# Pooling projections ahead of the convolution's in a two-layer hybrid mixer step, with the early expert-row slots reordered

## The chip, the cores and the metric

One core of a Trainium2 chip runs the whole program. The metric is the device time of one execution in microseconds (us), lower is better. A run of this kernel is compared by its median.

## What is computed

Two layers (DEPTH = 2) over 128 prompt tokens and 512 latent tokens, model width 1024, all in float32. Each layer is a mixer and then an expert layer, both with a gated residual:

```python
def mixer(h, lp, l, ctx):
    z = h @ lp['w_in']
    zp, zn, zc, zd = z[..., :o1], z[..., o1:o2], z[..., o2:o3], z[..., o3:]
    y_pool = pool_branch(zp, lp['pool_w'], lp['pool_scale'])      # means over windows 2, 4, 8, 16 minus the input
    y_conv = conv_branch(zc, ...)                                 # u = a * sigmoid(b), 31 taps, layer norm, silu
    y_nat  = softmax_attend(...) if ctx is None else nat_latent(...)
    o_diff = diff_attend(...)                                     # q and k are rms-normed (and rotated for latents)
    out = merge_branches(h, (y_pool, y_nat, y_conv, y_diff), ...)

def peer_ffn(h, w_query, sub_keys, u_tab, v_tab):
    # per token 8 heads: top 16 of 128 keys twice, top 16 of their 256 sums -> 128 expert indices e, gates g
    act = gelu(einsum('thkd,td->thk', u_tab[e], h))
    return einsum('thk,thkd->td', g * act, v_tab[e])
```

The outputs are the prompt's and the latents' tokens and the prompt's keys and values of both layers.

## The kernel before

The program is written by hand, one instruction stream for each engine, with semaphores between them. Nothing is planned at run time: an engine does its work in the order of its code, and so a wait holds up everything behind it on that engine.

**Weights.** `ORDER` (lines 47 to 53) lists all 512 KB weight chunks in the order of use. SyncE loads them into a ring of six slots (`RING`), each load waiting until PE has used the chunk six places earlier. Within a layer the chunks of the input projection come first: `C_CONV` 8 chunks (cb0, ca0, cb1, ca1, ... cb3, ca3: the sigmoid half and the linear half of the convolution's input, by groups of 128 channels), then `C_POOL` 4 chunks (pl0 to pl3), then values (`C_V`), then queries and keys (`C_QK`). The host packs them in the same order in `kernel`.

**PSUM banks.** `latent_units` and `prompt_units` list the results that PE makes (the "units", named as their chunks) and give them banks 0 to 3 in turn; a unit may start when the one four places before it in that list has been taken out of its bank by its reader.

**The latent front** (the stage between the prompt's mixer and the latents' attention, once in each layer):
- PE (lines 2092 to 2134) projects cb0, ca0, ... ca3, pl0 to pl3, then dv0 to dv3 and nv0 to nv3, then 16 q/k units, each followed two units later by the transposes (line 2120) of a unit that DVE has normed. `project` is line 1896, the units with tokens on the output partitions are line 2088.
- ACT (lines 905 to 1000) applies the sigmoid to each cb (line 909), copies each pl into `yT` (line 912), copies dv, copies nv into `vst` and sends it to a scratch tensor in HBM (line 923, semaphores `vb_out`), then takes the squares and roots for the q/k norms.
- DVE (lines 1555 to 1640) first does the prompt's expert routing, `route`, in pieces: for each c from 0 to 3 it takes 36 steps of the generator (it has 70 for each half of the heads; a half ends with the indices in `peidx` and semaphore `p_idx`), then waits for ca{c} and multiplies it into `U` (line 1570). Then come the taps: 4 first ones (line 1582) and 120 further ones (line 1580) of 128 x 512 elements. Then, for each q/k unit, the norm (lines 1592 to 1623) and one of the 16 early expert rows of the prompt, a dot product (line 1450) and an addition (line 1460).
- POOL (lines 622 to 660) clears buffers, then for each of the four groups waits until pl{g} is copied and computes its window means (`pool_means`, lines 562 to 577; lines 635 and 638 around it). After that it gathers the first 16 of the prompt's 128 expert rows, each an indirect DMA (line 648) into one of three slots.

**The early rows' slots.** `prow0` holds three places of the arena, at 20096, 22144 and 24704, each 2048 long. The first lies over `vst` (20096 to 21120), the third over the prompt's scores, `pscores` (24704 to 26752), which `route` reads and overwrites. Row i goes to slot i % 3. Before the first gather POOL waits for the v rows' write-out and for the first half of the indices:

```python
                for i in range(2):
                    gp.wait_ge(vb_out[i], 32 * (l + 1))
                gp.wait_ge(p_idx, 2 * l + 1)
                for i in range(EARLY):
                    if i >= 3:
                        gp.wait_ge(p_acc, l * PAIRS + i - 2)
```

**The prompt's mixer** is a list of steps, `PSTEPS`, that PE, ACT and DVE each walk through; the `K_...` constants are step numbers. `K_CONV` = 4 to 11 are the eight convolution chunks, `K_POOL` = 12 to 15 the pooling chunks, `K_DV`, `K_NV`, `K_QK` the rest of the input projection, one chunk a step. From step `K_TAPS` on DVE does `TAPS` = 5 taps of 128 x 128 (line 1320) at each step, ahead of what else the step has for it (q/k reduce at line 1334 in steps 27, 31, 35 and 39). All 124 must be done before step `K_LNM` - 1 = 41. POOL pools pl0 to pl3 beside it (lines 598 to 607, again with `pool_means`) and then loads the prompt's sub-keys. In layer 0 this mixer runs alone at the start of the program. In layer 1 its steps are spread over the expert stretch of layer 0: `gather_of(k)` gives the gather at which step k is made.

**The experts of the latents** follow each layer's mixer: 512 indirect gathers (line 699) into eight slots, with a dot product, a weight and four matmuls for each.

Of the kernel before, what the change touches and what calls it, by code (L numbers as in the profile page):

```python
# [10 lines left out]
ACT = mybir.ActivationFunctionType  # L11
# [4 lines left out]
D = 1024  # L16
# [27 lines left out]
NADA, ADA_GROUPS = 48, 3  # L44
C_CONV, C_POOL, C_V, C_QK, C_MERGE, C_OUT, C_QUERY, NCH = 0, 8, 12, 20, 36, 84, 92, 108

# [40 lines left out]

K_RMS1, K_CONV, K_POOL, K_DV, K_NV, K_QK = 1, 4, 12, 16, 20, 24
K_LNM, K_PW, K_LNV, K_ATT = 42, 43, 44, 46
K_DR, K_MERGE, K_OUT, K_RMS2, K_QUERY, K_HN, PSTEPS = 59, 66, 98, 107, 110, 127, 129  # L90
K_TAPS, TAPS = K_POOL, 5
K_ADA = K_QK + 16
# [61 lines left out]
def latent_units(l):  # L154

    names = [("rms1", None)] * (l == 0)
    for c in range(4):
        names += [(f"cb{c}", C_CONV + 2 * c), (f"ca{c}", C_CONV + 2 * c + 1)]
    names += [(f"pl{g}", C_POOL + g) for g in range(4)]
    for i, b in enumerate(("dv", "nv")):  # L160
# [24 lines left out]
def prompt_units(l):  # L185

    names = [("rms1", None)]
    for c in range(4):
        names += [(f"cb{c}", C_CONV + 2 * c), (f"ca{c}", C_CONV + 2 * c + 1)]
    names += [(f"pl{g}", C_POOL + g) for g in range(4)]  # L190
    names += [("dv", C_V + 3), ("nv", C_V + 7), ("dq", C_QK + 3), ("dk", C_QK + 7), ("tdq", None), ("nq", C_QK + 11),
# [98 lines left out]
def backbone(nc, xT, cT, w, ada, small, rowg, lamrow, clay, poolw, subk, rope, edge, mask, bias, ckn, ckd,  # L290
             cvn, cvd, experts, y_prompt, y_sample, o_nk, o_nv, o_dk, o_dv):
    with ExitStack() as cx:
# [114 lines left out]
        prow = [at(arena, a, 2 * D) for a in (16512, 18560, 10368, 14464)]  # L407
        prow0 = [at(arena, a, 2 * D) for a in (20096, 22144, 24704)]
        yacc0, yacc = at(arena, 27392, D), at(arena, 22656, D)
# [128 lines left out]
        def _(gp):  # L538
# [81 lines left out]
            for l in range(DEPTH):  # L620
# [19 lines left out]

                for i in range(2):
                    gp.wait_ge(vb_out[i], 32 * (l + 1))
                gp.wait_ge(p_idx, 2 * l + 1)
                for i in range(EARLY):
                    if i >= 3:
                        gp.wait_ge(p_acc, l * PAIRS + i - 2)
                    pause(gp)
                    gp.indirect_dma_start(row_of(i), None, experts,
                                          bass.IndirectOffsetOnAxis(ap=peidx[:, i:i + 1], axis=0)).then_inc(p_row0[i % 3], 16)
# [59 lines left out]
        def _(act):  # L709
# [11 lines left out]
            def prompt_mixer(l):  # L721
# [4 lines left out]
                for k in range(PSTEPS):  # L726
# [3 lines left out]
                    if k == K_RMS1 + 2:  # L730
                        act.wait_ge(p_lamsum, l + 1)
                        act.activation(lam[:, 2:4], lam[:, 0:2], ACT.Exp).then_inc(p_lamexp, 1)
                    if K_CONV <= k < K_POOL and (k - K_CONV) % 2 == 0:
                        c = (k - K_CONV) // 2
                        wait_unit(act, u(f"cb{c}"))
                        if c >= 2:
                            wait_freed(act, u(f"ca{c - 2}"))
                        act.activation(psg[:, c % 2, :], bank(u(f"cb{c}"), P), ACT.Sigmoid).then_inc(free_of(u(f"cb{c}")), 1)
                    if K_POOL <= k < K_DV:
                        name = u(f"pl{k - K_POOL}")  # L740
                        wait_unit(act, name)
                        act.activation(pyT[:, k - K_POOL, :], bank(name, P), ACT.Copy).then_inc(free_of(name), 1)
# [158 lines left out]
            for l in range(DEPTH):  # L901
                def u(name):
                    return ("L", l, name)

                for c in range(4):
                    wait_unit(act, u(f"cb{c}"))
                    if c >= 2:
                        act.wait_ge(u_ready, 4 * l + c - 1)
                    act.activation(at(T, 512 + 512 * (c % 2), LAT), bank(u(f"cb{c}")), ACT.Sigmoid).then_inc(free_of(u(f"cb{c}")), 1)
                for g in range(4):  # L910
                    wait_unit(act, u(f"pl{g}"))
                    act.activation(yT[:, g, :], bank(u(f"pl{g}")), ACT.Copy).then_inc(free_of(u(f"pl{g}")), 1)
                for t in range(NL):
# [247 lines left out]
        def _(v):  # L1161
# [102 lines left out]
            def prompt_mixer(l):  # L1264
# [21 lines left out]
                for k in range(PSTEPS):  # L1286
# [18 lines left out]
                    if k == K_RMS1 + 3:  # L1305
                        v.wait_ge(p_lamexp, l + 1)
                        own.link(v.tensor_tensor(lam[:, 4:5], lam[:, 3:4], lam[:, 2:3], ALU.subtract))
                        own.link(v.tensor_tensor(lam[:, 4:5], lam[:, 4:5], cl[:, 0:1], ALU.subtract))
                    if K_CONV <= k < K_POOL and (k - K_CONV) % 2:
                        c = (k - K_CONV) // 2  # L1310
# [548 lines left out]
        def _(pe):  # L1859
# [53 lines left out]
            def prompt_mixer(l):  # L1913
# [7 lines left out]
                for k in range(PSTEPS):  # L1921
                    if k == K_RMS1:
                        pe.wait_ge(p_sq, 2 * l + 1)
                        sums(u("rms1"), P, [psq[:, d, :] for d in range(KD)])
                    if K_CONV <= k < K_POOL:
                        if k == K_CONV:
                            pe.wait_ge(p_h, 2 * l + 1)
                        c = (k - K_CONV) // 2
                        project(u(f"ca{c}" if (k - K_CONV) % 2 else f"cb{c}"), C_CONV + k - K_CONV, P, h_of)
                    if K_POOL <= k < K_DV:  # L1930
                        project(u(f"pl{k - K_POOL}"), C_POOL + k - K_POOL, P, h_of)
# [139 lines left out]
            for l in range(DEPTH):  # L2071
# [24 lines left out]
                def h_first(k):  # L2096
                    pe.wait_ge(h_ready, 24 * l + k + 1)
                    return h_in(k)

                for c in range(4):  # L2100
                    project(u(f"cb{c}"), C_CONV + 2 * c, 512, h_in if c else h_first)
                    project(u(f"ca{c}"), C_CONV + 2 * c + 1, 512, h_in)
                for g in range(4):
                    project(u(f"pl{g}"), C_POOL + g, 512, h_in)
                for i, name in enumerate(("dv", "nv")):
# [355 lines left out]
```

## Time and profile before

| | |
|---|---|
| median of 3 runs | 5036.49 us |
| lowest, highest | 5024.90, 5039.98 us |
| the profiled execution: its own time | 5034.44 us |
| its span in the trace | 5032.6 us |
| PE busy | 4011.1 us, 80% |
| DVE busy | 3393.3 us, 67% |
| ACT busy | 1668.6 us, 33% |
| POOL busy | 1633.8 us, 32% |
| mean granted TensorE clock | 0.856 of full |
| HBM traffic | 333 GB/s over the span |

Times in the trace count from the span's start. PE is TensorE's matmul side, DVE VectorE, ACT ScalarE, POOL GpSimd; L1580 is line 1580 of the kernel. The bracket at the end of a timeline row is the time that the engine stood idle before it, and what released it. A row with a count is a merged group: its second number is the time from the start of its first to the end of its last instruction, so that neighbours may overlap by a little. A busy share says how full an engine is and not whether anything waits for it; that is read from the chain of waits and from the idle times. In the twelve chunks of the latent front each chunk is 8 matmuls in the code and 16 in the trace.

### The profile page before, as it was taken

The page shows a single profiled execution, that of the slowest core. Times are in us where ns is not written, and L with a number is a line of the kernel's source. Part 1 is how long each engine was busy: PE and PEld are TensorE (multiplying, and loading weights), DVE is VectorE, ACT ScalarE, POOL GpSimd, SP SyncE. Part 2 cuts the span into 40 slices and gives each one's busy share as a digit, 9 for nine tenths or more (in the row PEclk, how much of TensorE's full clock was granted, in tenths as well). Part 3 has the DMA queues.
Part 4 walks back from the last instruction along what each step waited for, and adds up shares of the span by engine and source line. Part 5 has one row for each costly group of instructions (what it writes and reads, how often), then busy time and mean ns, then how long its engine had stood idle before and what let it go on. Part 6 is the DMA issues. An engine that isn't in the chain of part 4 may idle for free.

```text
span 5032.6 us, 55071 instructions
## 1 busy us (share of the span) xinstructions
PE 4011.1 (80%) x18548; PEld 1873.9 (37%) x18548; DVE 3393.3 (67%) x7296; ACT 1668.6 (33%) x4902; POOL 1633.8 (32%) x1593
## 2 busy tenths in 40 slices
PE   7999899998777766677767998999887866666666
PEld 4764465446433311134433445644553411111111
DVE  4259766777786676774454986777778767576544
ACT  1211643112233434643333045411223433333333
POOL 3004212221344454443333322222224433444332
PEclk9899999999888788888887998999888976766666
DMA  8852537998899999999998252399979999999998
GB/s 310 292 158 99 182 130 291 357 353 322 347 420 420 414 420 420 419 403 418 418 417 355 78 173 76 133 360 359 345 308 420 420 421 421 420 417 420 421 421 353
DMA packets 277146, 1677.79 MB, mean 333 GB/s; under 512 B 31808, under 2 KB 31856, under 8 KB 112384
## 3 DMA queue, kind: packets, MB, share of 16 engines
q0 software_dynamic: 190896, 1365.43, 67.0%
q1 hardware_dynamic: 82944, 302.03, 16.6%
q10 hardware_dynamic: 3024, 6.82, 0.3%
q8 instruction: 148, 2.42, 0.2%
q14 instruction: 134, 1.10, 0.1%
HBM read 1667.33 MB, written 6.82 MB: 333 GB/s over the span
## 4 chain that ended last, share of the span: by engine, by line
DMA 47%; PE 23%; DVE 18%; issue 5%; ACT 5%; POOL 1%; SPq 0%; DVEq 0%; POOLq 0%; ACTq 0%
DMA arena<-experts,bsb 36%; DMA arena<-experts,peidx 11%; PE ps L2329 5%; PE ps L1896 5%; DVE arena L1792 4%; DVE arena L1580 4%; PE ps L2088 2%; PE ps L2171 2%; DVE arena L1460 2%; PE ps L2193 2%; PE ps L2004 2%; DMA wring<-w 1%; PE ps L2210 1%; ACT T L1112 1%; POOL arena L699 1%
## 5 line engine op out<-in xcount | busy, mean ns | idle before, releaser
L2329 PE MATMUL ps<-arena,T 64*64 64x512 f32 x8192 | 1449.8, 799 | 814.9 <-ACT T L1112 813.5
L1792 DVE CUSTOM_DVE_ANT_0 arena<-arena,h_sb 128x1024 f32<-128x1024 f32 x1024 | 1256.5, 1227 | 973.2 <-DMA arena<-experts,bsb 970.5
L699 POOL DMA_INDIRECT arena<-experts,bsb x1024 | 1102.9, 1077 | 1729.3 <-PE ps L2329 1556.3
L2329 PEld LDWEIGHTS ps<-arena,T 64*64 64x64 f32 x8192 | 264.5, 159 | 1820.6 <-ACT T L1112 1724.9
L1108 ACT ACTIVATE bsb<-T 128x1 f32<-128x1 f32 x1024 | 207.0, 202 | 1548.4 <-DVE T L1792 1546.9
L1896 PE MATMUL ps<-h_sb,wring 128*128 128x256 f32 (+2 forms) x2304 | 544.7, 396 | 26.4 <-DVE h_sb L1544 12.4
L2230 PE MATMUL ps<-h_sb,wring 128*128 128x512 f32 x1024 | 454.1, 596 | 26.6 <-DVE arena L1717 24.4
L1896 PEld LDWEIGHTS ps<-h_sb,wring 128*128 128x128 f32 x2304 | 394.8, 206 | 212.9 <-issue 179.7
L682 POOL DMA_INDIRECT arena<-experts,peidx x224 | 231.3, 1033 | 658.1 <-DVE arena L1460 589.2
L1450 DVE CUSTOM_DVE_ANT_0 arena<-arena,h_sb 128x1024 f32<-128x1024 f32 x256 | 312.8, 1222 | 189.5 <-DMA arena<-experts,peidx 188.5
L1112 ACT ACTIVATE T<-pair,bsb 128x64 f32<-128x64 f32 x1024 | 355.9, 348 | 33.6
L2088 PE MATMUL ps<-wring,h_sb 128*128 128x512 f32 x768 | 336.8, 596 | 0.0
L1109 ACT ACTIVATE bsb<-bsb,T 128x1 f32<-128x1 f32 x1024 | 301.4, 294 | 33.2
L2230 PEld LDWEIGHTS ps<-h_sb,wring 128*128 128x128 f32 x1024 | 192.9, 190 | 281.4 <-issue 233.8
L1460 DVE SCALAR_TENSOR_TENSOR arena<-arena,T 128x1024 f32<-128x1024 f32 x224 | 286.7, 1280 | 0.8 <-ACT T L863 0.8
L862 ACT ACTIVATE T<-T 128x1 f32<-128x1 f32 x224 | 45.3, 202 | 604.5 <-DVE T L1450 604.5
L2235 PE MATMUL ps<-arena,wring 128*128 128x512 f32 x512 | 230.2, 592 | 0.0
L2088 PEld LDWEIGHTS ps<-wring,h_sb 128*128 128x128 f32 x768 | 145.3, 192 | 174.8 <-issue 174.8
L1580 DVE SCALAR_TENSOR_TENSOR arena<-arena,sm 128x512 f32<-128x512 f32 x240 | 186.0, 850 | 0.0
L1896 PE MATMUL ps<-arena,wring 128*128 128x256 f32 (+1 forms) x768 | 161.3, 369 | 25.3 <-DVEq L1723 24.5
L2171 PE MATMUL ps<-arena 64*128 64x128 f32 (+2 forms) x512 | 150.2, 429 | 18.0 <-ACT T L1003 15.8
L1896 PEld LDWEIGHTS ps<-arena,wring 128*128 128x128 f32 x768 | 135.8, 207 | 67.9 <-DVEq L1723 26.1
(335 smaller groups left out, 4304.0 us busy)
## 6 DMA issues: line engine op xcount, KB each, us to landing
wring<-w SPq DMA_DIRECT2D x576, 512.0 KB, 6.7
arena<-experts,bsb POOLq DMA_INDIRECT x1024, 16.2
bsb<-bias POOLq DMA_DIRECT2D x16, 512.0 KB, 4.0
arena<-subk POOLq DMA_DIRECT2D x4, 1024.0 KB, 9.0
arena<-experts,peidx POOLq DMA_INDIRECT x256, 8.1
arena<-v_scratch POOLq DMA_DIRECT2D x64, 64.0 KB, 2.1
x_sb<-xT POOLq DMA_DIRECT2D x1, 2048.0 KB, 9.4
v_scratch<-arena ACTq DMA_DIRECT2D x8, 256.0 KB, 2.0
```

The source lines that it names most:

```text
L699: gp.indirect_dma_start(rows[:, n % NS, :], None, experts, bass.IndirectOffsetOnAxis(ap=eidx[:, t % 2, i:i + 1], axis=0)).then_inc(row_in[ ...
L1109: own.link(act.activation(wcol[:, i:i + 1], gel[:, i:i + 1], ACT.Copy, scale=gate[:, t % 2, i:i + 1]))
L1112: act.activation(diag[:, n % ND, :], pair[:], ACT.Copy, scale=wcol[:, i:i + 1]).then_inc(diag_ok, 1)
L1450: v.tensor_tensor_reduce(e, e, htok(NL), 1.0, 0.0, ALU.mult, ALU.add, d).then_inc(p_dot, 1)
L1460: v.scalar_tensor_tensor(yacc0 if i < EARLY else yacc, row, weight_of(i), yacc0 if i <= EARLY else yacc, ALU.mult, ALU.add).then_inc(p_acc, 1)
L1580: op = v.scalar_tensor_tensor(acc[:, c, :], U[:, c, 1 + k:1 + k + LAT], S(col), acc[:, c, :], ALU.mult, ALU.add)
L1792: v.tensor_tensor_reduce(e, e, htok(t), 1.0, 0.0, ALU.mult, ALU.add, dots[:, t % 2, i:i + 1]).then_inc(dot, 1)
L1896: mm = pe.matmul(bank(key, cols), chunk_of(s, l, c)[:, k * P:(k + 1) * P], src(k), start=(k == 0), stop=(k == KD - 1))
L2088: mm = pe.matmul(bank(key), h_sb[:, t, k, :], chunk_of("L", l, c0 + q)[:, kk * 512:(kk + 1) * 512], start=(k == 0), stop=(k == KD - 1))
L2171: mm = pe.matmul(ps[:, b, start % 512:start % 512 + width], q, k, start=True, stop=True, skip_group_check=True)
L2230: mm = pe.matmul(ps[:, s % 2, :], chunk_of("L", l, c)[:, k * P:(k + 1) * P], h_in(k), start=(k == 0), stop=(k == KD - 1))
L2329: mm = pe.matmul(ps[64 * half:64 * half + 64, 6 + g, :], diag[tok, n % ND, :], rows[tok, n % NS, D + half * 512:D + (half + 1) * 512], sta ...
```

## The change

- The four pooling chunks come before the eight convolution chunks: in the weight stream, in the units' banks, and in the code of PE and ACT, for the latents and for the prompt. DVE's code for the latents is unchanged.
- In the prompt's steps `K_POOL` = 4, `K_CONV` = 8; the taps start at step 16 (`K_DV`) and not at 12.
- The early slots are taken in the order 22144, 24704, 20096. The first gather waits for the first half of the indices alone, the second also for the second half, the third also for the write-out of the v rows.

```diff
-C_CONV, C_POOL, C_V, C_QK, C_MERGE, C_OUT, C_QUERY, NCH = 0, 8, 12, 20, 36, 84, 92, 108
+C_POOL, C_CONV, C_V, C_QK, C_MERGE, C_OUT, C_QUERY, NCH = 0, 4, 12, 20, 36, 84, 92, 108
...
-K_RMS1, K_CONV, K_POOL, K_DV, K_NV, K_QK = 1, 4, 12, 16, 20, 24
+K_RMS1, K_POOL, K_CONV, K_DV, K_NV, K_QK = 1, 4, 8, 16, 20, 24
...
-K_TAPS, TAPS = K_POOL, 5
+K_TAPS, TAPS = K_DV, 5
...
 def latent_units(l):
     names = [("rms1", None)] * (l == 0)
+    names += [(f"pl{g}", C_POOL + g) for g in range(4)]
     for c in range(4):
         names += [(f"cb{c}", C_CONV + 2 * c), (f"ca{c}", C_CONV + 2 * c + 1)]
-    names += [(f"pl{g}", C_POOL + g) for g in range(4)]
...
 def prompt_units(l):
     names = [("rms1", None)]
+    names += [(f"pl{g}", C_POOL + g) for g in range(4)]
     for c in range(4):
         names += [(f"cb{c}", C_CONV + 2 * c), (f"ca{c}", C_CONV + 2 * c + 1)]
-    names += [(f"pl{g}", C_POOL + g) for g in range(4)]
...
-        prow0 = [at(arena, a, 2 * D) for a in (20096, 22144, 24704)]
+        prow0 = [at(arena, a, 2 * D) for a in (22144, 24704, 20096)]
...
-                for i in range(2):
-                    gp.wait_ge(vb_out[i], 32 * (l + 1))
                 gp.wait_ge(p_idx, 2 * l + 1)
                 for i in range(EARLY):
+                    if i == 1:
+                        gp.wait_ge(p_idx, 2 * (l + 1))
+                    if i == 2:
+                        for h in range(2):
+                            gp.wait_ge(vb_out[h], 32 * (l + 1))
                     if i >= 3:
                         gp.wait_ge(p_acc, l * PAIRS + i - 2)
...
+                for g in range(4):
+                    wait_unit(act, u(f"pl{g}"))
+                    act.activation(yT[:, g, :], bank(u(f"pl{g}")), ACT.Copy).then_inc(free_of(u(f"pl{g}")), 1)
                 for c in range(4):
                     wait_unit(act, u(f"cb{c}"))
...
-                for g in range(4):
-                    wait_unit(act, u(f"pl{g}"))
-                    act.activation(yT[:, g, :], bank(u(f"pl{g}")), ACT.Copy).then_inc(free_of(u(f"pl{g}")), 1)
...
+                for g in range(4):
+                    project(u(f"pl{g}"), C_POOL + g, 512, h_in if g else h_first)
                 for c in range(4):
-                    project(u(f"cb{c}"), C_CONV + 2 * c, 512, h_in if c else h_first)
+                    project(u(f"cb{c}"), C_CONV + 2 * c, 512, h_in)
                     project(u(f"ca{c}"), C_CONV + 2 * c + 1, 512, h_in)
-                for g in range(4):
-                    project(u(f"pl{g}"), C_POOL + g, 512, h_in)
```

The bounds of the prompt's `if K_CONV <= k < K_POOL` and `if K_POOL <= k < K_DV` tests on PE, ACT and DVE are changed to fit the new step numbers, PE's wait for the modulated rows moves to the first pooling step, and the host packs the pooling columns first.

## Rows read from the trace of the kernel before

**Rows 1.** The page, chain that ended last: shares of the span by engine
```profile
DMA 47%; PE 23%; DVE 18%; issue 5%; ACT 5%; POOL 1%; SPq 0%; DVEq 0%; POOLq 0%; ACTq 0%
```

**Rows 2.** Chain of waits, latent front of layer 0: start us, us, engine, tile, line
```profile
392.11 93.41 DVE arena L1580 x120
```

**Rows 3.** Timeline of PE there: start us, us, engine, line, out<-in, count, [idle before]
```profile
324.46 82.64 PE L1896 MATMUL ps<-h_sb,wring 128*128 128x512 f32 x192 [0.73 <-issue]
...
406.94 75.70 PE L2088 MATMUL ps<-wring,h_sb 128*128 128x512 f32 x176
...
492.59 1.12 PE L2120 MATMUL ps<-ident,T 128*128 128x128 f32 x4 [9.96 <-DVE T L1623]
...
493.50 8.29 PE L2088 MATMUL ps<-wring,h_sb 128*128 128x512 f32 x16
```

**Rows 4.** Timeline of DVE, the same front
```profile
333.68 0.28 DVE L1205 FIND_INDEX8 arena<-arena 128x8 uint32<-128x128 f32 x1
...
338.47 0.69 DVE L1570 TENSOR_TENSOR arena<-ps,T 128x512 f32<-128x512 f32 x1 [4.51 <-PE ps L1896]
...
358.94 0.67 DVE L1570 TENSOR_TENSOR arena<-ps,T 128x512 f32<-128x512 f32 x1
...
368.74 0.67 DVE L1570 TENSOR_TENSOR arena<-ps,T 128x512 f32<-128x512 f32 x1
...
389.09 0.68 DVE L1570 TENSOR_TENSOR arena<-ps,T 128x512 f32<-128x512 f32 x1
```

**Rows 5.** Latent front of layer 1: chain, chain, timeline of DVE
```profile
2769.83 15.42 PE ps L1896 x32
...
2840.35 92.46 DVE arena L1580 x120
...
2785.27 0.69 DVE L1570 TENSOR_TENSOR arena<-ps,T 128x512 f32<-128x512 f32 x1 [2.79 <-PE ps L1896]
```

**Rows 6.** Timeline of POOL, front of layer 0
```profile
387.27 0.61 POOL L635 COPY bsb<-arena 128x512 f32<-128x512 f32 x1 [57.99 <-ACT arena L912]
...
423.08 1.58 POOL L638 TENSOR_TENSOR arena<-bsb 128x512 f32<-128x512 f32 x1
...
468.09 18.37 POOL L648 DMA_INDIRECT arena<-experts,peidx  x1 [43.42 <-issue]
...
486.76 0.96 POOL L648 DMA_INDIRECT arena<-experts,peidx  x1 [0.30 <-issue]
```

**Rows 7.** Windows of line 1580: stretch us, DVE busy (count), clock, DMA share, GB/s
```profile
390.00:425.00 35.00, 32.97 (x29) 1.00 0.14 45
...
440.00:468.00 28.00, 28.00 (x43) 1.00 0.33 112
...
468.00:485.50 17.50, 17.50 (x27) 1.00 0.00 0
```

**Rows 8.** Timeline of DVE, first dot product of the early rows
```profile
492.46 1.22 DVE L1450 CUSTOM_DVE_ANT_0 arena<-arena,h_sb 128x1024 f32<-128x1024 f32 x1
```

**Rows 9.** Prompt's front, layer 0: three of the chain, three of DVE, one of POOL
```profile
40.17 24.21 PE ps L1896 x192
...
89.66 4.82 DVE arena L1320 x15
...
98.14 3.94 DVE arena L1320 x15
...
58.50 20.04 DVE L1320 SCALAR_TENSOR_TENSOR arena<-arena,sm 128x128 f32<-128x128 f32 x76
...
85.65 0.69 DVE L1334 TENSOR_REDUCE stp<-T 128x8 f32<-128x512 f32 x1 [7.11 <-ACT T L757]
...
108.81 0.69 DVE L1334 TENSOR_REDUCE stp<-T 128x8 f32<-128x512 f32 x1 [3.10 <-ACT T L757]
...
59.48 19.22 POOL L601 COPY arena<-arena 128x128 f32<-128x128 f32 x1 [42.54 <-ACT arena L742]
```

**Rows 10.** Windows of all engines in the experts of layer 0
```profile
1800.00:1840.00 40.00, 26.74 (x124) 6.93 (x124) 27.36 (x83) 11.85 (x42) 20.98 (x26) 0.92 1.01 419
```

More of the change, by code:

```diff
@@ L732, in prompt_mixer @@
                         act.activation(lam[:, 2:4], lam[:, 0:2], ACT.Exp).then_inc(p_lamexp, 1)
-                    if K_CONV <= k < K_POOL and (k - K_CONV) % 2 == 0:
+                    if K_CONV <= k < K_DV and (k - K_CONV) % 2 == 0:
                         c = (k - K_CONV) // 2
@@ L738, in prompt_mixer @@
                         act.activation(psg[:, c % 2, :], bank(u(f"cb{c}"), P), ACT.Sigmoid).then_inc(free_of(u(f"cb{c}")), 1)
-                    if K_POOL <= k < K_DV:
+                    if K_POOL <= k < K_CONV:
                         name = u(f"pl{k - K_POOL}")
@@ L1308, in prompt_mixer @@
                         own.link(v.tensor_tensor(lam[:, 4:5], lam[:, 4:5], cl[:, 0:1], ALU.subtract))
-                    if K_CONV <= k < K_POOL and (k - K_CONV) % 2:
+                    if K_CONV <= k < K_DV and (k - K_CONV) % 2:
                         c = (k - K_CONV) // 2
@@ L1924, in prompt_mixer @@
                         sums(u("rms1"), P, [psq[:, d, :] for d in range(KD)])
-                    if K_CONV <= k < K_POOL:
-                        if k == K_CONV:
-                            pe.wait_ge(p_h, 2 * l + 1)
+                    if k == K_POOL:
+                        pe.wait_ge(p_h, 2 * l + 1)
+                    if K_CONV <= k < K_DV:
                         c = (k - K_CONV) // 2
                         project(u(f"ca{c}" if (k - K_CONV) % 2 else f"cb{c}"), C_CONV + k - K_CONV, P, h_of)
-                    if K_POOL <= k < K_DV:
+                    if K_POOL <= k < K_CONV:
                         project(u(f"pl{k - K_POOL}"), C_POOL + k - K_POOL, P, h_of)
@@ L2381 @@
         ca, cb = _col_chunks(wi[:, 2048:2560]), _col_chunks(wi[:, 2560:3072])
+        parts.append(_col_chunks(wi[:, 0:512]))
         for c in range(4):
             parts += [cb[c:c + 1], ca[c:c + 1]]
-        parts.append(_col_chunks(wi[:, 0:512]))
         for s in (4096, 1536, 3072, 3584, 512, 1024):
```

## The prediction

> **What bounds the kernel now.** I read the page's chain by engine first, then the chain of waits of the two latent fronts, then each engine's timeline there. Over the whole run DMA holds 47% of the chain, PE 23% and DVE 18% [rows 1]: the expert stretches are bound by gathers, the parts between them by PE and DVE in turn. The change edits the two fronts of the latent mixers and the prompt's front, so those count.
>
> In the latent front of layer 0 the chain passes from PE to DVE when ca0 is done, at 338.47, and stays there through the 120 filter taps, 93.41 us, until 485.5 [rows 2]. PE runs ahead: 12 chunks in 82.64 us and 11 units in 75.70 us, without a gap, that is 6.87 us a chunk; then it has four units in the four banks, and sits idle 9.96 us until DVE has finished the first norm [rows 3]. So until the first transpose DVE sets the end and PE has slack. DVE itself does 36 routing steps until 333.96, waits 4.51 us for ca0, and then never waits again: ca0, ca1, ca2, ca3 are taken at 338.47, 358.94, 368.74 and 389.09, between them routing [rows 4]. Whatever delays ca0 beyond DVE's 36 steps delays the taps one for one.
>
> **The change part by part.**
>
> *Latent fronts: four pooling chunks ahead of cb0.* PE projects pl0 to pl3 first. DVE's code is not touched, it still does 36 routing steps and then waits for ca0, which is now the sixth chunk instead of the second. 4 x 6.87 = 27.5 us later: DVE takes ca0 at 366.0. Do the other three make it worse? ca1 is ready at 324.46 + 8 x 6.87 = 379.4 and wanted at 358.94 + 27.5 = 386.4; ca2 ready at 393.2, wanted 396.2; ca3 ready at 406.9, wanted 416.6. PE's bank claims are met too (ca2 needs ca0's bank, free at 367, wanted at 386). So the delay stays 27.5 us a front, 55.0 us for both: the front of layer 1 has the same shape, PE 15.42 us for two chunks and then DVE, which waits 2.79 us for ca0 [rows 5].
>
> *Pooling leaves the taps.* POOL's pooling runs today from 387.27 to 424.66 [rows 6], over the first taps. The taps in 390 to 425 are 29 in 32.97 us, 1.14 us each; without POOL they are 43 in 28.00 us, 0.652 us each [rows 7]. After the change pl0 is copied by about 332 (324.46 + 6.87 and a copy), and POOL works group after group as pl1 to pl3 arrive, until about 365 (by its present pace of 37.4 us for four groups it would be 369). DVE stands idle from 334 to 366, so almost nothing is beside it. Then 120 taps take 120 x 0.652 = 78.2 us instead of 93.41 and 92.46 [rows 2, 5]: 15.2 and 14.3 us back. Bounds: nothing back (the taps slow for another reason), and all 120 at 0.648, the rate of the next row, 27 in 17.50 (15.6 us). I take the 0.652, the longer of the two stretches. Some short DVE operations ahead of the taps also lie beside pooling now; I leave them out of the sum, they could return 1 us a front.
>
> *Early rows and their slots.* Gather 0 no longer waits for the v rows' write-out, only for the first half of the routing, so it is issued at about 386 instead of 468. Gather 1 waits for the second half (about 416), gather 2 for the write-out (464). What is queued behind them on POOL is only further gathers, paced by DVE's additions. Does an earlier row shorten anything? The first dot product starts at 492.46 right behind the norm, with no idle time [rows 8]: no gain. Today gather 0, issued at 468.09 beside the taps, is held 18.37 us until the taps end, and gather 1 follows at 486.76 [rows 6]. So gather 1 or 2 may again be held until the taps end, at worst as late behind them as gathers 0 and 1 are now: no loss. While it was held, the 27 taps beside it took 0.648 us each [rows 7], so it does not slow them. Cost 0, cover: DVE's taps and the norm behind them; without that cover a row would cost the 18.37 us at most.
>
> *PE's longer pause.* PE stands still 10 us before the first transpose now, and 10 + 27.5 - 15 = 22 us after. Its first unit after the pause takes 8.29 us, against 6.88 [rows 3], so it already pays the slow start; I take 0 more, with 1.4 us a front as the bound.
>
> *Prompt's front, layer 0.* PE is the chain here: 12 chunks of 16 short matmuls, 24.21 us from 40.17 [rows 9], in whatever order. ca3 is now the last of them, at 64.4, and the taps begin there, 7 us later than today. Today 80 of them are done before the first q/k reduce at 85.65, with 7.11 us idle left [rows 9]. After: 12 steps x 5 = 60 taps from 64.6, 15.8 us at 20.04 / 76 = 0.264 us, ending at 80.4, still ahead of 85.65. Twenty taps move behind it, sixteen of them between the third and the fourth q/k unit, where DVE idles 3.10 us for ACT and PE, and four behind the fourth reduce. In return POOL's first copy, today held 19.22 us by the taps, runs in the gap before them, and 15 taps between the first two units take 3.94 us instead of 4.82 [rows 9]: 0.9 us earlier at the second unit. Then 108.81 - 3.10 - 0.9 + 16 x 0.263 = 109.0 for the fourth reduce against 108.81, and four taps, 1.05 us, of which some 0.7 hide the root that DVE waits for. Net +0.5 us; bounds -1 and +5 (all twenty exposed, nothing given back). The 1 MB load of the sub-keys behind POOL's pooling moves forward by about 35 us, beside PE's weight loads; at 419 GB/s [rows 10] it is 2.4 us of transfer, which the six-deep weight ring should cover: 0, bound 2.4.
>
> *Prompt's front, layer 1.* It is stepped by the expert gathers of layer 0. The DMA engines are full there, share 1.01 at 419 GB/s [rows 10], with DVE and POOL both having room; the same work moves by eight or four steps. 0, bounds -2 and +2.
>
> **Sum.** +55.0 - 15.2 - 14.3 + 0.5 = +26.0 us. The profiled execution took 5034.4 us (span 5032.6), 2 us under the median of 5036.5. So 5060.4 by the profile's own time; 2 us more for the median and 2 us less for the short operations left out: 5060. The later stages wait for this one and nothing there has slack for it, since the gathers of a layer need its routing.
>
> **The Trainium skill.** "SBUF — State Buffer", section "Who interferes with whom", says that DVE and GpSimd share a port pair which the first to start holds for its whole instruction, the other being blocked. Read against this change, a gather that starts just before the taps could hold DVE instead of the reverse; that is the third rival below. The same section infers that a two-input DVE operation leaves descriptor writing alone; the 18.37 us row disagrees, and the row decides.
>
> **Rivals.**
> 1. *No relief.* The taps are slow at their start for another reason, or the pooling still lies over them. For: POOL's four groups end only about a microsecond before DVE resumes. Against: the rate changes where POOL ends, in both layers. Time: 5036.5 + 55.0 + 0.5 = 5092. Chance 0.09.
> 2. *Faster: the delay is covered.* Place: DVE ahead of ca0. If the routing steps that DVE can do before its first wait were not 36 but all, some 60 us of work, ca0 at 366 would be in time and only the relief would be left, 5036.5 - 29.5 - some 7 us of old waits for ca0 = 5000. It decides if more than about 15 of the 27.5 us are covered in each front. Against it: the diff leaves the 36 steps and the wait as they are. Chance 0.04.
> 3. *A gather holds DVE.* Gather 1 is released by the last routing step, just as DVE turns to the taps; held and holding for 18.37 us a front it would give 5060 + 37 = 5097. Against: taps beside the held gather were not slower. Chance 0.04.
> 4. *The change is partly absorbed.* Half of the remaining 12 us a front is hidden, since PE, which stands still longer, has less to do behind, or the relief is larger than the taps show: 5040 to 5050. Against: PE is four units ahead and blocked by banks, so it can store up nothing more. Chance 0.08.
>
> The forecast has the other 0.75, its own range being 5050 to 5070.
>
> **How the numbers follow.** A measurement of this kernel tells about 0.3%, 15 us, from no change; the runs shown lie 15 us apart. Faster is rival 2: 0.04. Same is rival 4 and the lower edge of the forecast: 0.08 + 0.09 = 0.17. Slower is the rest, 0.79. The range reaches from the middle of rival 4 to some way towards rival 1, with unknown bounds of +5 and +3 us inside: 5045 to 5082.
>
> **What the profile of the changed kernel would show.** DVE idle before its first product with ca0: 32 us in layer 0 (4.5 now), 30 in layer 1. Taps at 0.65 us from the first, 78 to 79 us in all, beginning at about 417 and ending at about 497. POOL's pooling from 332 to 366. The first gather at 386, one held until the taps end. PE's pause before its first transpose at 22 us. The forecast is wrong if that DVE wait is under 20 us, if the taps still take 90 us, or if a dot product waits for a row.

## The result, and the profile after

| | before | after |
|---|---|---|
| median | 5036.49 us | 5065.82 us |
| lowest, highest of 5 runs | 5024.90, 5039.98 us | 5047.49, 5067.57 us |
| the profiled execution: its own time, its span | 5034.44, 5032.6 us | 5047.49, 5045.7 us |

The ratio of after to before is 1.0054, with a 95% interval of 1.0033 to 1.0075: slower by 27 us, against the forecast of 5060 us (a ratio of 1.0047). The execution that was profiled is the fastest of the five, and its span is only 13.1 us longer. So the change is read in this text by the length of its own stages, from the first projection of a latent front to its first transpose, and not by spans: everything else moves from run to run by several us (the first projection of layer 0 starts between 314.6 and 325.2 us in the profiles of this study, whatever the kernel). In after, every line number below the edits is 3 higher: the taps are L1583, the product with ca is L1573, a projection L1899, the transposes L2123.

First the timeline of PE in the front of layer 0 (the columns are those of [rows 3]):

```profile
319.41 82.64 PE L1899 MATMUL ps<-h_sb,wring 128*128 128x512 f32 x192 [0.73 <-issue]
401.89 75.70 PE L2091 MATMUL ps<-wring,h_sb 128*128 128x512 f32 x176
499.99 1.12 PE L2123 MATMUL ps<-ident,T 128*128 128x128 f32 x4 [22.40 <-DVE T L1626]
500.89 8.84 PE L2091 MATMUL ps<-wring,h_sb 128*128 128x512 f32 x16
```

PE's own two pieces have kept their length to the hundredth. What has grown is the pause in front of the first transpose, 22.40 us where it was 9.96 [rows 3], and DVE releases it as before. From 319.41 to 499.99 the front is 180.58 us; it was 492.59 - 324.46 = 168.13. Now the chain of waits through the same stretch (start us, us, engine, tile, line), with the pieces between left out:

```profile
319.41 41.45 PE ps L1899 x96
360.89 0.70 DVE arena L1573
...
381.44 0.60 DVE arena L1573
...
391.25 0.60 DVE arena L1573
...
410.70 0.70 DVE arena L1573
411.54 1.92 DVE arena L1585 x4
413.45 79.52 DVE arena L1583 x120
```

The chain leaves PE after 96 matmuls, that is six chunks, and not after two. It then stays on DVE to the end, and the taps, 93.41 us before [rows 2], are 79.52 us long. DVE's idle time before its first product with ca0 shows in its timeline, and the later products have no bracket. Here are the products of layer 0:

```profile
360.89 0.69 DVE L1573 TENSOR_TENSOR arena<-ps,T 128x512 f32<-128x512 f32 x1 [31.98 <-PE ps L1899]
...
381.36 0.67 DVE L1573 TENSOR_TENSOR arena<-ps,T 128x512 f32<-128x512 f32 x1
```

Against 4.51 us of waiting [rows 4] that is 27.5 us more. In layer 1, the first product, the taps of the chain and PE's pause read:

```profile
2816.38 0.69 DVE L1573 TENSOR_TENSOR arena<-ps,T 128x512 f32<-128x512 f32 x1 [31.68 <-PE ps L1899]
```

```profile
2869.39 79.53 DVE arena L1583 x120
```

```profile
2955.94 1.12 PE L2123 MATMUL ps<-ident,T 128*128 128x128 f32 x4 [22.86 <-DVE T L1626]
```

The bookkeeping of the two fronts, each term the difference of two rows, before and after:

| | layer 0 | layer 1 |
|---|---|---|
| first projection to ca0's product | 14.01 to 41.48: +27.47 | 15.44 to 44.34: +28.90 |
| ca0's product to the 120 taps | 53.64 to 52.56: -1.08 | 55.08 to 53.01: -2.07 |
| the 120 taps | 93.41 to 79.52: -13.89 | 92.46 to 79.53: -12.93 |
| the taps' end to the first transpose | 7.07 to 7.02: -0.05 | 7.01 to 7.02: 0.0 |
| front | 168.13 to 180.58: +12.45 | 169.99 to 183.90: +13.91 |

Together +26.4 us. Of this, 1.4 us in layer 1 is no cost of the change. PE starts that front, behind a pause of 3.44 us, with a granted clock of 0.50 of full, 1.2 GHz, and how long this lasts differs from run to run: the mean over the first 7 us is 0.79 in before and 0.59 in after. The changed kernel run once more has 0.80 there, and it takes ca0 42.90 us behind the first projection, which is +27.46 as in layer 0. Here are PE's first projections and DVE's first product in layer 1 of this second run, and then PE's first projections there in after:

```profile
2771.71 84.06 PE L1899 MATMUL ps<-h_sb,wring 128*128 128x512 f32 x192 [3.45 <-DVE h_sb L1495]
2814.61 0.69 DVE L1573 TENSOR_TENSOR arena<-ps,T 128x512 f32<-128x512 f32 x1 [30.25 <-PE ps L1899]
```

```profile
2772.04 85.50 PE L1899 MATMUL ps<-h_sb,wring 128*128 128x512 f32 x192 [3.44 <-DVE h_sb L1495]
```

With that start the two fronts cost 12.45 and 12.42 us, 24.9 together. Other fronts of layer 1 in this text carry the same scatter, up to 1.5 us. The q/k stages behind the fronts, to the matmul with the pooling weights, are 116.03 and 115.16 us long, where they were 115.49 and 115.55.

POOL, in its own timeline, now pools ahead of everything; its first and last pooling rows and its first four gathers are:

```profile
327.28 0.61 POOL L635 COPY bsb<-arena 128x512 f32<-128x512 f32 x1 [3.07 <-ACT arena L910]
...
357.09 1.26 POOL L638 TENSOR_TENSOR arena<-bsb 128x512 f32<-128x512 f32 x1
381.90 1.07 POOL L651 DMA_INDIRECT arena<-experts,peidx  x1 [23.55 <-DVE peidx L1255]
411.57 1.09 POOL L651 DMA_INDIRECT arena<-experts,peidx  x1 [28.60 <-DVE peidx L1255]
463.06 30.71 POOL L651 DMA_INDIRECT arena<-experts,peidx  x1 [50.41 <-DMA v_scratch<-arena]
508.40 0.94 POOL L651 DMA_INDIRECT arena<-experts,peidx  x1 [14.63 <-DVE arena L1460]
```

All of the pooling but its first 1.6 us lies in DVE's idle time. Gathers 0 and 1 go out as soon as their indices are there, gather 2 is held 30.71 us, until the taps end at 493. DVE's first two dot products have no bracket:

```profile
499.85 1.22 DVE L1453 CUSTOM_DVE_ANT_0 arena<-arena,h_sb 128x1024 f32<-128x1024 f32 x1
...
505.74 1.22 DVE L1453 CUSTOM_DVE_ANT_0 arena<-arena,h_sb 128x1024 f32<-128x1024 f32 x1
```

The windows of the taps (stretch in us, DVE busy with the count, clock, DMA share, GB/s):

```profile
412.00:440.00 28.00, 26.63 (x41) 1.00 0.35 122
440.00:463.00 23.00, 23.00 (x35) 1.00 0.38 126
463.00:493.70 30.70, 29.96 (x46) 0.79 0.00 0
```

The three windows count 41 + 35 + 46 = 122 taps, though there are 120: a tap that lies over a border is counted on both sides. So a rate read by dividing such a window by its count is too low. The whole run of taps gives 79.52 / 120 = 0.663 us each, and the third window, beside the held gather, shows no slower taps than the first two. The granted clock, 0.79 over the third window, falls while PE stands still, which it does from 477.59 on: 1.00 until 480, 0.50 from 482 until behind the first transpose. In before it falls in the pause too, behind the window up to 485.5 that [rows 7] shows: 0.50 from 486 to 492.6. So PE starts again at the lower clock in both kernels, and the longer pause adds little to that.

### The profile page after: what moved, and what is told of

Its sections match the earlier page's. It is cut to its first block, busy times and chain, and to the rows that moved or that the text cites. A ratio compares the mean times of both kernels' runs of the same rounds, so it can differ in the third digit from the quotient of the medians.

```text
span 5045.7 us, 55073 instructions
## 1 busy us (share of the span) xinstructions
PE 4000.5 (79%) x18548; PEld 1866.0 (37%) x18548; DVE 3358.7 (67%) x7296; ACT 1668.9 (33%) x4902; POOL 1614.2 (32%) x1593
## 4 chain that ended last, share of the span: by engine, by line
DMA 46%; PE 26%; DVE 17%; issue 5%; ACT 5%; POOL 1%; DVEq 0%; SPq 0%; another core or an unknown queue 0%; POOLq 0%; ACTq 0%
DMA arena<-experts,bsb 35%; DMA arena<-experts,peidx 10%; PE ps L1899 6%; PE ps L2332 5%; DVE arena L1795 4%; DVE arena L1583 3%; PE ps L2091 2%; PE ps L2174 2%; PE ps L2196 2%; DVE arena L1463 2%; PE ps L2007 2%; PE ps L2213 1%; PE ps L1906 1%; ACT T L1115 1%; PE ps L2233 1%
## 5 line engine op out<-in xcount | busy, mean ns | idle before, releaser
L702 POOL DMA_INDIRECT arena<-experts,bsb x1024 | 1086.3, 1061 | 1742.6 <-PE ps L2332 1571.7
L1899 PE MATMUL ps<-h_sb,wring 128*128 128x256 f32 (+2 forms) x2304 | 545.1, 396 | 26.8 <-DVE h_sb L1547 12.8
L1899 PEld LDWEIGHTS ps<-h_sb,wring 128*128 128x128 f32 x2304 | 394.9, 206 | 210.0 <-issue 177.1
L685 POOL DMA_INDIRECT arena<-experts,peidx x224 | 233.3, 1041 | 648.5 <-DVE arena L1463 577.1
L651 POOL DMA_INDIRECT arena<-experts,peidx x32 | 90.7, 2833 | 404.6 <-DVE arena L1463 170.4
L1899 PE MATMUL ps<-arena,wring 128*128 128x256 f32 (+1 forms) x768 | 161.8, 370 | 27.6 <-DVEq L1726 26.8
L2174 PE MATMUL ps<-arena 64*128 64x128 f32 (+2 forms) x512 | 150.5, 429 | 18.1 <-ACT T L1006 15.8
L1899 PEld LDWEIGHTS ps<-arena,wring 128*128 128x128 f32 x768 | 135.7, 206 | 69.8 <-DVEq L1726 28.5
```

What stands on the lines that cost most here:

```text
L685: gp.indirect_dma_start(row_of(i), None, experts, bass.IndirectOffsetOnAxis(ap=peidx[:, i:i + 1], axis=0)).then_inc(p_row[i % NP], 16)
L702: gp.indirect_dma_start(rows[:, n % NS, :], None, experts, bass.IndirectOffsetOnAxis(ap=eidx[:, t % 2, i:i + 1], axis=0)).then_inc(row_in[ ...
L1899: mm = pe.matmul(bank(key, cols), chunk_of(s, l, c)[:, k * P:(k + 1) * P], src(k), start=(k == 0), stop=(k == KD - 1))
L2174: mm = pe.matmul(ps[:, b, start % 512:start % 512 + width], q, k, start=True, stop=True, skip_group_check=True)
```

## The experiments

Front means the time from a front's first projection to its first transpose, in the profile of the kernel named; ratios are to the kernel before, on the same chip. The fronts of before are 168.13 and 169.99 us, its q/k stages 115.49 and 115.55.

**Order without slots.** Base: after; the early slots and their waits as before.

```diff
-        prow0 = [at(arena, a, 2 * D) for a in (22144, 24704, 20096)]
+        prow0 = [at(arena, a, 2 * D) for a in (20096, 22144, 24704)]
...
+                for i in range(2):
+                    gp.wait_ge(vb_out[i], 32 * (l + 1))
                 gp.wait_ge(p_idx, 2 * l + 1)
                 for i in range(EARLY):
-                    if i == 1:
-                        gp.wait_ge(p_idx, 2 * (l + 1))
-                    if i == 2:
-                        for h in range(2):
-                            gp.wait_ge(vb_out[h], 32 * (l + 1))
```

> The changed kernel with the early slots and the waits of the early gathers put back as they were. Theory (only the order of the chunks costs, the slots nothing): the time of the changed kernel, 1.004 to 1.007 of the kernel before; from PE's first projection of a latent front to its first transpose 180.6 and 183.9 us as in the changed kernel; gather 0 held about 31 us until the taps end, gathers 1 and 2 within 3 us behind it, no dot product waiting. Rival (the gather that is held beside the taps, or a row that comes late, takes part of the time): over 3 us less in each front or in the q/k stage behind it.

Measured: 1.0048 (1.0034 to 1.0063), fronts 180.63 and 182.81 us. The first gather now waits for the write-out and is held in its turn, as POOL's timeline shows, and the row still comes in time:

```profile
469.52 30.18 POOL L648 DMA_INDIRECT arena<-experts,peidx  x1 [105.35 <-DMA v_scratch<-arena]
500.00 0.96 POOL L648 DMA_INDIRECT arena<-experts,peidx  x1 [0.30 <-issue]
```

So the whole of the loss is there without the new slots.

**Slots without order.** Base: before, with the slots and waits of after (the same diff, read the other way).

> The kernel before with only the new slots and gather waits. Theory: no difference, 0.998 to 1.002; the first gather is issued when POOL has finished pooling, near 425, and is held some 60 us until the taps end, without slowing them: the fronts stay at 168.1 and 170.0 us. Rival (a held gather slows the taps, or the later two gathers delay a dot product): fronts or q/k stage over 2 us longer.

Measured: 1.0006 (0.9994 to 1.0017), fronts 168.08 and 171.12 us. No effect of the slots can be told from nothing, and no dot product waits for a row with or without them; the 1.1 us of layer 1 are the start at the lower clock (0.63 over its first 7 us, 0.79 in before). The expectation missed where a gather is held: not the first, for 60 us, but the third, for 18. POOL's timeline:

```profile
418.11 1.26 POOL L651 DMA_INDIRECT arena<-experts,peidx  x1 [0.90 <-POOL arena L638]
419.68 0.96 POOL L651 DMA_INDIRECT arena<-experts,peidx  x1 [0.30 <-issue]
460.52 18.35 POOL L651 DMA_INDIRECT arena<-experts,peidx  x1 [39.89 <-DMA v_scratch<-arena]
```

The taps run from 384.6 to 478.1 here. The two gathers right behind the pooling pass beside them in a microsecond, the third, out of an idle time, is held until they end.

**The latents' order alone, and the prompt's alone.** Base: after. The order of one of the two streams is put back: its units, its chunks on PE and ACT, its place in the weight stream and, for the prompt, the step numbers.

```diff
-ORDER = [(_s, _l, _c) for _s, _l, _lo, _hi in PASSES for _c in range(_lo, _hi)]
+OLD = [*range(C_CONV, C_CONV + 8), *range(C_POOL, C_POOL + 4)]
+ORDER = [(_s, _l, OLD[_c] if _s == "F" and _c < 12 else _c) for _s, _l, _lo, _hi in PASSES for _c in range(_lo, _hi)]
```

(`"F"` puts the latents back and leaves the prompt's new order; `"P"` the reverse.)

> New order and slots for the latents, the old order for the prompt's mixer in both layers. Theory: +12.5 and +13.9 us in the two latent fronts and nothing else, together +26 us, ratio 1.005; the prompt's fourth q/k reduce as in the kernel before, 68.6 us behind its first projection. Rival (the prompt's new order costs 3 us or more, of the 29 between the medians): this one is that much faster than the changed kernel.

> New order for the prompt's mixer (and the new slots), the old order for the latents. Theory: the latent fronts are those of the kernel before, 168.1 and 170.0 us; the prompt's front of layer 0 is 0 to 1 us longer; total 0.999 to 1.001. Rival (twenty taps later cost their own time, or the moved sub-key load delays weights): 3 us or more before the prompt's attention starts, ratio 1.001 or more.

Measured: the latents' order alone 1.0051 (1.0032 to 1.0071), fronts 180.59 and 183.89 us; the prompt's alone 1.0006 (0.9995 to 1.0017), fronts 168.10 and 171.23 us (0.62 over the first 7 us of layer 1). All the cost that can be told is the latents' order, in the latent fronts.

**Pooling put back over the taps.** Base: after. POOL waits for DVE's last product with ca before it pools; nothing else moves.

```diff
+                gp.wait_ge(u_ready, 4 * (l + 1))
                 for g, win in enumerate(POOL_WINDOWS):
                     wait_freed(gp, ("L", l, f"pl{g}"))
```

> The changed kernel, but POOL begins the latents' pooling only when DVE has taken ca3, so that it lies over the first taps again. Theory (pooling beside the taps is what made them slow): the 120 taps go back from 78 to some 93 us in each front, the fronts to about 195 and 198 us, total some 29 us over the changed kernel, ratio 1.011. Rival (the first taps are slow for another reason, or became fast only because PE or ACT do less beside them): taps stay at 78 us, ratio 1.005.

Measured: 1.012 (1.0104 to 1.0136), fronts 196.37 and 199.13 us, 15.8 and 15.2 us longer than those of after. The chain's row of the taps:

```profile
416.57 93.42 DVE arena L1584 x120
```

Back at the 93.41 us of [rows 2], with pooling beside them and nothing else changed. So the relief was real, and the pooling was the cause of the slow start of the taps.

**Routing ahead.** Base: after. All of the prompt's routing goes before the first product with ca, so that DVE has work while PE is at the pooling chunks.

```diff
                 for c in range(4):
-                    for _ in range(36):
+                    for _ in range((140, 1, 0, 0)[c]):
                         next(routing_steps, None)
```

> The changed kernel, but DVE does all routing steps before it waits for ca0. Theory (the loss is DVE's wait for ca0 and nothing else): the wait disappears, but PE has ca3 only after its twelfth chunk, 82.5 us after its first, so that ca3 and not the routing now bounds the taps: fronts about 171 and 172 us, 10 us under the changed kernel in each, ratio 1.001 to 1.002. The forecast's second rival, which left out that bound, would have it 36 us under the kernel before. Rival (the wait for ca0 is only where a delay of PE shows): fronts as in the changed kernel.

Measured: 1.0029 (1.0018 to 1.0041), fronts 171.96 and 174.72 us. DVE's timeline, its four products:

```profile
374.74 0.68 DVE L1573 TENSOR_TENSOR arena<-ps,T 128x512 f32<-128x512 f32 x1
375.63 0.69 DVE L1573 TENSOR_TENSOR arena<-ps,T 128x512 f32<-128x512 f32 x1 [0.21 <-DVE arena L1573]
383.52 0.69 DVE L1573 TENSOR_TENSOR arena<-ps,T 128x512 f32<-128x512 f32 x1 [7.20 <-PE ps L1899]
397.25 0.69 DVE L1573 TENSOR_TENSOR arena<-ps,T 128x512 f32<-128x512 f32 x1 [13.04 <-PE ps L1899]
```

The wait for ca0 is gone, and in its place stand waits of 7.20 and 13.04 us for ca2 and ca3: the taps can't begin before PE has done twelve chunks (82.64 us), whatever DVE does. The fronts are as expected, 3.8 and 4.7 us longer than those of before, 8.6 of the roughly 14.6 us that the ratio gives (9 to 21 by its interval). The ratio is above the 1.001 to 1.002 expected; the q/k stages, 115.21 and 116.59 us, hold 0.8 us of the rest, and whether the remaining 5 are more than scatter no run here shows.

**Pooling behind the taps.** Base: before with the new slots. POOL pools only when the taps are done, a few instructions after each early gather.

```diff
+                def latent_means():
+                    gp.wait_ge(conv_done, l + 1)
                     for g, win in enumerate(POOL_WINDOWS):
...
+                        yield
+                pooling = latent_means()
...
                     gp.indirect_dma_start(row_of(i), None, experts,
...
+                    if i >= 2:
+                        for _ in range(3):
+                            next(pooling, None)
```

> The kernel before with its own order of chunks and the new slots, POOL's pooling held back until the taps are done and then given in pieces between the early gathers. Theory: the relief without the delay, taps 78 us in both layers, first transpose 15 us earlier in each front; POOL's 30 us of pooling now lie beside the q/k norms, of which up to 4 us a layer come back; ratio 0.994 to 0.996. Rival (contention costs the same wherever it is put): q/k stage 10 us or more longer in each layer, ratio 0.998 or more.

Measured: 0.9987 (0.9975 to 0.9998), fronts 158.01 and 159.54 us, q/k stages 121.79 and 121.80 us. The gain expected, a ratio of 0.994 to 0.996, did not come. Two things ate most of it. PE's timeline first:

```profile
317.02 82.64 PE L1913 MATMUL ps<-h_sb,wring 128*128 128x512 f32 x192 [0.73 <-issue]
399.50 75.70 PE L2105 MATMUL ps<-wring,h_sb 128*128 128x512 f32 x176
475.03 0.60 PE L2137 MATMUL ps<-ident,T 128*128 128x128 f32 x4
```

There is no bracket before the transposes: PE never stops, and 158.0 us is its own length of the front, so that only 10 us of the 15 or so could be used. Then DVE's groups of the q/k stage (count, busy us, mean ns of one, idle us before), with pooling beside them:

```profile
L1637 DVE TENSOR_TENSOR T<-T,rp 128x128 f32<-128x128 f32 x28 | 11.7, 476 | 0.2
L1622 DVE TENSOR_TENSOR T<-ps,st 128x512 f32<-128x512 f32 x15 | 10.4, 691 | 0.5
L1629 DVE TENSOR_TENSOR T<-T,rg 128x512 f32<-128x512 f32 x7 | 7.3, 1045 | 0.2
```

and the same three groups in the kernel before:

```profile
L1605 DVE TENSOR_TENSOR T<-ps,st 128x512 f32<-128x512 f32 x15 | 10.4, 691 | 0.5
L1620 DVE TENSOR_TENSOR T<-T,rp 128x128 f32<-128x128 f32 x28 | 6.3, 285 | 0.2
L1612 DVE TENSOR_TENSOR T<-T,rg 128x512 f32<-128x512 f32 x7 | 4.8, 691 | 0.2
```

The operations with both inputs in SBUF are longer, 476 ns for 285 and 1045 for 691; the one that reads a PSUM bank (`ps`) is 691 ns in both. The pooling takes its price wherever such an operation lies beside it. A small third part, in the same stage: with the gathers between pieces of pooling on POOL, one dot product in each layer waits for its row, 0.99 and 1.97 us.

**Routing split 50, 30, 30, 30.** Base: before. The idle time ahead of ca0 is filled with routing and taken from the later pieces.

```diff
                 for c in range(4):
-                    for _ in range(36):
+                    for _ in range((50, 30, 30, 30)[c]):
                         next(routing_steps, None)
```

> The kernel before with 50 routing steps ahead of ca0 and 30 ahead of each other one, in place of 36 each. Theory: the waits of 4.5 and 2.8 us for ca0 go, about 7 us together, ratio 0.9986, below what the timing tells from nothing, so read it in the fronts: about 164 and 167 us. Rival (ca1 or a later one is then waited for instead): fronts unchanged.

Measured: 0.9984 (0.9973 to 0.9995), median 5021.32 us against 5030.07, fronts 165.14 and 167.33 us, 3.0 and 2.7 us less. The wait for ca0 has gone, a wait of 1.23 us for ca2 has come. The 120 taps begin 4.5 and 4.0 us earlier behind the first projection, but take 94.96 and 93.81 us where they took 93.41 and 92.46: the pooling, which goes by PE, now lies over more of them.

**The split with one or two groups pooled behind the taps.** Base: before with the new slots, the split, and the generator of the run with pooling behind the taps, for the last one or two groups, two of its steps after each gather.

```diff
+                for _ in latent_means(range(3)):
+                    pass
+                pooling = latent_means(range(3, 4))
```

(With `range(2)` and `range(2, 4)` in the second.)

> The kernel before with 50/30/30/30 routing steps, the new slots, and only the last of the four pooling groups held back until the taps are done. Theory (DVE has only 10 us of front before PE bounds it, so relief beyond that is wasted and pooling among the q/k norms costs 6.3 us for all four groups): the split gives 3 us a front, the last group, a third of the pooling, gives some 5, fronts about 160 and 163 us, q/k stage 2 us longer; together 12 us, ratio 0.9975. Rival (the q/k stage pays as soon as any pooling is there): q/k stage 5 us or more longer, no gain over the split alone.

> The same with the last two groups held back. Theory: relief of 9 us, of which PE's bound (158 us) lets through 7, q/k stage 3 to 4 us longer; together 10 to 13 us, ratio 0.9975 to 0.998, no better than with one group. Rival (PE does not bound the front): fronts under 156 us.

Measured: one group 0.9987 (0.9975 to 0.9999), fronts 160.31 and 162.53 us, q/k stages 117.47 and 117.50; two groups 0.9985 (0.9974 to 0.9996), fronts 158.01 and 159.49 us, q/k stages 120.41 and 120.62. Front and q/k stage together take 283.6 and 285.5 us in before; one group behind takes 5.8 and 5.5 us off that, two groups 5.2 and 5.4, the split alone 3.1 and 2.9. What the first two gain in the front beyond the split, the q/k stage takes back in good part, and by the ratios the three can't be told apart. Both ratios are above what was expected, 0.9975 and 0.9975 to 0.998, but their intervals hold the 11.3 and 10.6 us that the stages give. The q/k stages are 2 us longer with one group, as expected, and 5 with two, for 3 to 4 expected.

**After, once more,** with those two on the same chip.

> The changed kernel again, beside the two others on one chip. Theory: 26 us over the kernel before from its two fronts, ratio 1.0052, so that the 29 us between the first medians are this and scatter. Rival (a further cost outside the fronts): 1.006 or more.

Measured: 1.0058 (1.0043 to 1.0073), fronts 180.53 and 182.41 us. That is 29 us (22 to 37), with 24.8 in the fronts. The interval holds both the 26 us expected and the rival's 1.006, so a small further cost outside the fronts is neither shown nor excluded; the q/k stages, 116.23 and 116.14 us, hold 1.3 of it.

## Why the prediction was right

The forecast was that the loss of four chunks ahead of ca0 outweighs the taps' relief. The medians differ by 29 us, the ratio gives 27 (17 to 38), the sum said 26.0, of which the forecast of 5060 took off 2 for the short operations, and the two fronts give 24.9 to 26.4. The mechanism is the one forecast; that the total is so near is in part luck, as two terms missed in opposite ways. Step by step:

- *ca0 four chunks later, nothing covers it*: right. +27.47 us in layer 0 for the 27.5. In layer 1 it is +28.90 in the profile of after and +27.46 in the one of the same kernel run again, which started that front as before did. The waits were given as 32 and 30 and are 31.98 and 31.68 (30.25 in the second run). That ca1, ca2 and ca3 would be in time is right too: their products have no bracket.
- *The taps without pooling*: the mechanism is shown by the run that puts pooling back (93.42 us). The term was mis-sized: 78.2 us was forecast and 79.52 measured, 1.3 us a front, because the 0.652 came from a window whose two border taps are counted as whole ones. Its bound of 0.648 had the same fault. The short operations, left out of the sum and counted with 2 us in the forecast, gave back 1.08 and 2.07 us, 3.2 together, and so made up for part of it.
- *Early rows and slots, cost 0*: no cost can be told, by the runs with one of the two halves. A gather was held 30.71 us until the taps end, gather 2 and not 1, and no dot product waits.
- *PE's pause*: 22.40 and 22.86 us for 22. The unit behind it takes 8.84 and 7.96 us where it took 8.29 and 8.36, so that it did pay the slow start already, with a granted clock of 0.50 ahead of it in both kernels. The q/k stages of the four profiles in which the latents have the new order and nothing else of their front's work is moved are 115.16 to 116.54 us, at most 1 us longer than in before, inside the bound of 1.4.
- *Pooling from 332 to 366*: it starts 7.9 us after the first projection (forecast 7.5) and ends 38.9 us after it (forecast 41.5).
- *The prompt's front, +0.5*: +0.6 to +1.1. From its first projection to the centring of the convolution it took 73.10 us and takes 74.17 us, 74.04 in the run with the old slots and 73.73 in the one with the prompt's order alone. The fourth reduce lies 68.80 us behind that first projection (68.8 forecast, 68.64 before), so that the error is in the last step, which was to hide 0.7 us of it. In the measured time it can't be told from nothing: 1.0006 (0.9995 to 1.0017).

Of the rivals, *no relief* falls with the taps' 79.52 us. *A gather holds DVE* falls with the tap rate beside the held gather. *Partly absorbed* falls with the fronts, +24.9 to +26.4 for +26. *The delay is covered* was rightly held unlikely, but its price was wrong: it gave 5000 us if all routing came first, and the run that does this has a ratio of 1.0029, 15 us over the kernel before. The step left out that the taps need ca3, PE's twelfth chunk, and DVE's code begins them only behind all four products, so with pooling first they can't start before 83 us from the first projection.

"SBUF — State Buffer" of the Trainium skill, section "Who interferes with whom", has DVE and GpSimd exclude each other on their port pair. The trace agrees for POOL's pooling: 0.663 us a tap without it, about 1.15 with it (1.14 by the window of [rows 7], whose border tap is counted whole), and an operation that reads PSUM keeps its 691 ns. That a two-input operation leaves the writing of descriptors alone, as the section infers, is true in these runs of some gathers (1.26 us beside the taps) and not of others (30.71 us).

## What to carry to other kernels

Before moving producers, ask for each consumer what it does while it waits: here DVE had exactly 36 routing steps and a wait in a fixed order, so a chunk that came 27.5 us later came 27.5 us later for all. Taking one engine off another's shared port is worth having, but the relief was 14 us for a price of 28, and a filler of the idle time (14 more routing steps ahead of the first wait) won 3 us a layer with one edited line. When an engine is relieved, look which one bounds the stage next, since here PE allowed 10 us and no more.

## What the runs showed of the hardware that was not expected

A gather (descriptor writing on POOL) beside an unbroken run of two-input taps on DVE is held in some cases and passes in others. It passes in 1.2 to 1.4 us where it follows other POOL work by under a microsecond: 418.11 in the run with the slots alone, likewise in both layers of the runs with the prompt's order alone, with pooling put back over the taps and with one or two groups behind, and the gather behind it passes too. (Gathers 0 and 1 of after go out while DVE is still at routing and at the four first taps, so they show neither.) It is held to the very end of the taps where POOL had stood idle: 18.37 us [rows 6], 30.71 and 30.18 us above, and in the run with pooling back over the taps after an idle time of only 13.47 us:

```profile
450.70 1.26 POOL L652 DMA_INDIRECT arena<-experts,peidx  x1 [0.90 <-POOL arena L639]
452.26 0.96 POOL L652 DMA_INDIRECT arena<-experts,peidx  x1 [0.30 <-issue]
466.69 44.11 POOL L652 DMA_INDIRECT arena<-experts,peidx  x1 [13.47 <-DMA v_scratch<-arena]
```

The prompt's first copy, held 19.22 us beside its taps after 42.54 us of idle time [rows 9], is no gather and shows the same. In after it has no taps beside it and takes 0.29 us. The pattern held in every run of this study; what makes it was not tried. The gather that passed was in each case also the first one behind the pooling, so the idle time itself is not shown to be the reason. The held gather cost nothing here, since no dot product waited for its row.
